# Prompt probabilities turned in two rounded products, output tiles in other banks, and the root in one activation

### Which function is being tuned?

```python
h = _rmsnorm(x, norm_pre)
proj = jnp.einsum('bld,dn->bln', h, w_in)
...
s = jnp.where(mask[None, :, None, None], s, -jnp.inf)
sink = ...
pr = jax.nn.softmax(jnp.concatenate([s, sink], axis=-1), axis=-1)[..., :-1]
o = jnp.einsum('bnkgts,bnskd->bntkgd', pr.astype(q.dtype), vb.astype(q.dtype))
...
yg = yg * lax.rsqrt(jnp.mean(yg * yg, axis=-1, keepdims=True) + EPS)
...
mix = jnp.einsum('bln,nd->bld', jnp.concatenate([y_ssd, y_att, y_sc], axis=-1), w_out)
x = x + _rmsnorm(mix, norm_post)
gate = jax.nn.sigmoid(jnp.einsum('bld,de->ble', x, ple_gate).astype(jnp.float32))
e = jnp.einsum('blp,pd->bld', p, ple_proj).astype(jnp.float32)
x = x + (gate * e).astype(x.dtype)
```

### What was edited?

- The four heads' prompt probabilities get a high part (`PR_HI`, fp32r, on ScalarE) and a rest (`PR_LO`, on VectorE) as they are scaled. TensorE multiplies both by a rounded identity, in place of one transpose each.
- The second output tile goes to the side bank `YO`. Output tiles 2 to 15 swap main banks, and the counts of fills follow.
- The reciprocal root starts from one activation, `Abs_reciprocal_sqrt`, in place of `Ln` and `Exp`; VectorE's refinement stays.

```diff
+        ID_R = probs.enter_context(nc.sbuf_tensor("id_rounded", [P, P], F32R))[:, :]
+        PR_HI = probs.enter_context(nc.sbuf_tensor("probs_hi", [P, 4 * 3 * P], F32R))...
+        PR_LO = probs.enter_context(nc.sbuf_tensor("probs_lo", [P, 4 * 3 * P], F32R))...
...
-        YB, YO = Bank("yb", 2, 4, 4, 1), Bank("yo", 3, 5, 2)
+        YB, YO = Bank("yb", 2, 4, 4, 1), Bank("yo", 3, 5, 3, 1)
...
         def fill(L, b, n):
-            return L * (GATE_F + KT // 2 - 1) + n + 1
+            return L * (GATE_F + KT // 2 - 1 - b) + n + 1
+
+        def out_bank(L, i):
+            if i == 1:
+                return YO.t, YO.free, YO.in_post(L, 0)
+            b = (i + 1) % 2 if i else 0
+            return MAIN[b], bank_free[b], fill(L, b, OUT_F + max(i - 1, 0) // 2)
...
 # TensorE
                         for c in range(3):
-                            last = tr(bk.t[:, c * P:c * P + P], PR[:, j, c * P:c * P + P], ID)
+                            mm(bk.t[:, c * P:c * P + P], PR_HI[:, j, c * P:c * P + P], ID_R, start=True, stop=False)
+                            last = mm(bk.t[:, c * P:c * P + P], PR_LO[:, j, c * P:c * P + P], ID_R, start=False, stop=True)
...
                         if k == 8:
+                            wait(prob_hi, it(L, g, 5, 4))
                             wait(att_prob, it(L, g))
...
 # out_pair
                         for m in range(2):
+                            bank, free, n = out_bank(L, m)
                             if part == 0 and k == 0:
-                                wait(bank_free[m], fill(L, m, OUT_F))
+                                wait(free, n)
...
 # ScalarE
             def rsqrt(bank, ready, inv, eps_col, warm=True):
                 if warm:
-                    fn(ONE[:, :], CST[:, C_ONE:C_ONE + 1], ACT.Ln)
+                    fn(ONE[:, :], CST[:, C_ONE:C_ONE + 1], ACT.Abs_reciprocal_sqrt)
                 act.wait_ge(bank.full, ready)
-                fn(RV[:, :], bank.t[:, 0:T], ACT.Ln, scale=inv, bias=CST[:, eps_col:eps_col + 1]).then_inc(norm_read, 1)
-                act.drain()
-                fn(RS[:, :], RV[:, :], ACT.Exp, scale=-0.5).then_inc(norm_ln, 1)
+                fn(RS[:, :], bank.t[:, 0:T], ACT.Abs_reciprocal_sqrt, scale=inv, bias=CST[:, eps_col:eps_col + 1]).then_inc(root_made, 1)
...
                         if k == 6:
+                            act.wait_ge(den_ready, it(L, g))
+                            for j in range(4):
+                                for c, (c0, c1) in enumerate(((0, P), (P, 3 * P))):
+                                    last = fn(PR_HI[:, j, c0:c1], PR[:, j, c0:c1], ACT.Copy, scale=DEN[:, 2 * j + c:2 * j + c + 1])
+                                last.then_inc(prob_hi, 1)
                             act.wait_ge(smp_max, it(L, g))
+                            fn(ID_R, ID, ACT.Copy).then_inc(prob_hi, 1)
...
 # VectorE
             def rsqrt(bank, n, inv, eps, meanwhile=None):
-                dve.wait_ge(norm_read, n)
-                ts(RA[:, :], bank.t[:, 0:T], -0.5 * inv, -0.5 * eps, ALU.mult, ALU.add)
                 if meanwhile is not None:
                     split_lo(meanwhile)
-                dve.wait_ge(norm_ln, n)
+                dve.wait_ge(root_made, n)
+                ts(RA[:, :], bank.t[:, 0:T], -0.5 * inv, -0.5 * eps, ALU.mult, ALU.add)
...
                         if k == 6:
                             wait_alone(dve, "dve", att_exp, it(L, g))
                             half_over_den(0, 8)
+                            ts(DEN[:, 0:8], DEN[:, 0:8], 0.5, None, ALU.mult).then_inc(den_ready, 1)
+                        if k == 7:
                             for j in range(4):
+                                dve.wait_ge(prob_hi, it(L, g, 5, j))
                                 for c, (c0, c1) in enumerate(((0, P), (P, 3 * P))):
-                                    last = ts(PR[:, j, c0:c1], PR[:, j, c0:c1], DEN[:, 2 * j + c:2 * j + c + 1], 0.5,
-                                              ALU.mult, ALU.mult)
+                                    last = stt(PR_LO[:, j, c0:c1], PR[:, j, c0:c1], DEN[:, 2 * j + c:2 * j + c + 1],
+                                               PR_HI[:, j, c0:c1].bitcast(F32), ALU.mult, ALU.subtract)
                             last.then_inc(att_prob, 1)
-                        if k == 7:
                             wait_alone(dve, "dve", smp_exp, it(L, g))
```

More of the change, by code:

```diff
@@ L197, in hybrid_step @@
         QS = cut(2 * T).rearrange("p (t n) -> p t n", n=T)
+        QZ_AT = at[0]
         QZ = cut(NB * NSM + 4 * NS)
         KCUR = cut(T)
+        PT_AT = at[0]
         KC = cut(NB * P)
@@ L223, in hybrid_step @@
         VT = cut(2 * 3 * P).rearrange("p (t n) -> p t n", t=2)
+        probs = ExitStack()
+        probs.enter_context(nc.sbuf_tensor("ahead_of_id", [P, QZ_AT], F32))
+        ID_R = probs.enter_context(nc.sbuf_tensor("id_rounded", [P, P], F32R))[:, :]
+        probs.enter_context(nc.sbuf_tensor("ahead_of_hi", [P, PT_AT - QZ_AT - P], F32))
+        PR_HI = probs.enter_context(nc.sbuf_tensor("probs_hi", [P, 4 * 3 * P], F32R))[:, :].rearrange("p (j n) -> p j n", j=4)
+        probs.enter_context(nc.sbuf_tensor("ahead_of_lo", [P, PR_AT - PT_AT - 4 * 3 * P], F32))
+        PR_LO = probs.enter_context(nc.sbuf_tensor("probs_lo", [P, 4 * 3 * P], F32R))[:, :].rearrange("p (j n) -> p j n", j=4)
+        probs.close()
         post = ctx.enter_context(ExitStack())
@@ L291, in hybrid_step @@
         ac_ready, ac_stored, dec_in = sem("ac_ready"), sem("ac_stored"), sem("dec_in")
-        norm_read, norm_ln = sem("norm_read"), sem("norm_ln")
+        root_made = sem("root_made")
         npre_in, npre_first, u_hi, u_lo = sem("npre_in"), sem("npre_first"), sem("u_hi"), sem("u_lo")
@@ L308, in hybrid_step @@
             sem(n) for n in ("att_max", "att_exp", "att_prob", "smp_max", "smp_exp", "smp_prob"))
+        den_ready, prob_hi = sem("den_ready"), sem("prob_hi")
         pt_ready, pts_ready, os_ready, att_done = (
@@ L815, in out_pair, with out_tile @@
                         for m in range(2):
+                            bank, free, n = out_bank(L, m)
                             if part == 0 and k == 0:
-                                wait(bank_free[m], fill(L, m, OUT_F))
+                                wait(free, n)
                             wait_half(u + m, k)
-                            last = product(MAIN[m][:, 0:T], u + m, k, hi, lo, k, part == 0 and k == 0, part == 1 and k == KT - 1)
+                            last = product(bank[:, 0:T], u + m, k, hi, lo, k, part == 0 and k == 0, part == 1 and k == KT - 1)
                             if k % 8 == 7:
                                 last.then_inc(halves_used, 1)
-                def out_tile(u, b, fb):
-                    wait(bank_free[b], fb)
+                def out_tile(u, i):
+                    bank, free, n = out_bank(L, i)
+                    wait(free, n)
                     for k in range(KT):
                         wait_half(u, k)
-                        last = product(MAIN[b][:, 0:T], u, k, HHI, HLO, k, k == 0, False)
+                        last = product(bank[:, 0:T], u, k, HHI, HLO, k, k == 0, False)
                         if k % 8 == 7:
@@ L831, in out_tile @@
                         wait_half(u + 1, k)
-                        last = product(MAIN[b][:, 0:T], u + 1, k, YHI, YLO, k, False, k == KT - 1)
+                        last = product(bank[:, 0:T], u + 1, k, YHI, YLO, k, False, k == KT - 1)
                         if k % 8 == 7:
@@ L837, in _ @@
                 out_pair(unit(L, OUT_U0 + 2), 1)
+                pe.sem_inc(YO.full, 1)
                 for mp in range(1, KT // 2):
                     for m in range(2):
-                        out_tile(L * LAYER_U + mp * 4 + (OUT_U0 + 2 * m), m, fill(L, m, OUT_F + mp))
+                        out_tile(L * LAYER_U + mp * 4 + (OUT_U0 + 2 * m), 2 * mp + m)
                         if mp == 1 and m == 0:
@@ L851, in _ @@
                         if bk in (0, 1):
-                            wait(bank_free[bk], fill(L, bk, E_F + n))
+                            wait(bank_free[bk], fill(L, bk, E_F - bk + n))
                             e, filled = MAIN[bk][:, 0:T], e_filled[bk]
@@ L870, in _ @@
                 for m in range(2):
-                    wait(bank_free[m], fill(L, m, GATE_F))
+                    wait(bank_free[m], fill(L, m, GATE_F - m))
                 wait(A0.free, A0.in_post(L, 2))
@@ L891, in _ @@
                 for i in range(4, KT):
-                    project(unit(L, GATE_U0 + i), i % 2, fill(L, i % 2, GATE_F + i // 2 - 1))
+                    project(unit(L, GATE_U0 + i), i % 2, fill(L, i % 2, GATE_F - i % 2 + i // 2 - 1))
         @block.scalar
@@ L1252, in keep_mix @@
                         act.wait_ge(state_stored, L * (G * 16) + (G * 16 + 16))
-                    fn(MSQ[m][:, :], MAIN[m][:, 0:T], ACT.Square).then_inc(mix_sq, 1)
+                    bank, free, _ = out_bank(L, i)
```

(5 more changed lines are left out.)

### Where does the old version spend its time?

One profiled execution on the slowest core, in us unless ns is written; L12 is line 12 of the kernel. 1 busy time (PEld: TensorE's weight loads), 2 busy tenths in 40 slices (PEclk: granted clock), 3 DMA queues, 4 the chain that ended last, 5 costly groups with the idle time before them and its releaser, 6 DMA issues.

```text
span 2021.6 us, 39083 instructions
## 1 busy us (share of the span) xinstructions
PE 2000.6 (99%) x15530; PEld 1950.8 (96%) x15530; DVE 1390.8 (69%) x2297; ACT 1100.3 (54%) x2126; POOL 83.5 (4%) x165
## 2 busy tenths in 40 slices
PE   8999999999999999999999999999999999999999
PEld 8999999999999999999999999999999999999999
DVE  8876866867876864458687767668668678644564
ACT  7656556456556633355465655565564565333532
POOL 1010000000000000000000100100000000000000
PEclk9999999999999999999999999999999999999999
DMA  7565664655565466556656546646646654655564
GB/s 241 167 210 182 212 200 157 204 191 165 169 226 174 137 205 205 179 175 202 193 160 198 192 149 200 214 134 212 202 154 203 191 166 153 221 178 179 162 212 136
DMA packets 121333, 374.70 MB, mean 185 GB/s; under 512 B 28832, under 2 KB 34736, under 8 KB 120000
## 3 DMA queue, kind: packets, MB, share of 16 engines
q1 hardware_dynamic: 113856, 344.82, 53.5%
q10 hardware_dynamic: 6288, 24.49, 3.0%
q0 software_dynamic: 1008, 2.90, 0.4%
HBM read 343.84 MB, written 32.08 MB: 186 GB/s over the span
## 4 chain that ended last, share of the span: by engine, by line
PE 93%; DVE 3%; DMA 1%; ACT 1%; DVEq 1%; issue 1%; ACTq 0%; SPq 0%
PE main L531 28%; PE main L533 27%; PE main L532 27%; DVE wlo L1371 1%; PE yo L689 1%; DVEq L1873 1%; PE yb L674 1%; PE a L674 1%; DVE y_or_x L1875 1%; DVE h_lo L1371 0%; DVE mix L1872 0%; DMA raw<-wts 0%; PE t L628 0%; PE t L796 0%; PE t L785 0%
## 5 line engine op out<-in xcount | busy, mean ns | idle before, releaser
L531 PE MATMUL main<-h_hi,whi 128*128 128x288 f32 x3728 | 1113.0, 299 | 10.4 <-DVEq L1676 3.1
L532 PE MATMUL main<-h_lo,whi 128*128 128x288 f32 x3728 | 1099.6, 295 | 0.0
L533 PE MATMUL main<-h_hi,wlo 128*128 128x288 f32 x3728 | 1096.7, 294 | 0.0
L1371 DVE TENSOR_TENSOR wlo<-raw,whi 128x1024 fp32r<-128x1024 f32 x568 | 690.4, 1222 | 328.5 <-ACT whi L906 312.9
L906 ACT ACTIVATE whi<-raw 128x1024 fp32r<-128x1024 f32 x568 | 578.6, 1053 | 274.6 <-DMA raw<-wts 160.4
L531 PEld LDWEIGHTS main<-h_hi,whi 128*128 128x128 f32 x3728 | 698.6, 187 | 25.5 <-issue 13.0
L532 PEld LDWEIGHTS main<-h_lo,whi 128*128 128x128 f32 x3728 | 699.8, 188 | 2.9 <-issue 1.9
L533 PEld LDWEIGHTS main<-h_hi,wlo 128*128 128x128 f32 x3728 | 701.8, 188 | 0.0
L531 PE MATMUL main<-yssd_hi,whi 128*128 128x288 f32 x640 | 189.4, 296 | 0.1
L532 PE MATMUL main<-yssd_lo,whi 128*128 128x288 f32 x640 | 189.5, 296 | 0.0
L533 PE MATMUL main<-yssd_hi,wlo 128*128 128x288 f32 x640 | 189.2, 296 | 0.0
(11 more groups left out here) (341 smaller groups left out, 1871.9 us busy)
## 6 DMA issues: line engine op xcount, KB each, us to landing
raw<-wts SPq DMA_DIRECT2D x568, 512.0 KB, 3.8
work<-s_t SPq DMA_DIRECT2D x32, 512.0 KB, 5.4
ssm_s<-work ACTq DMA_DIRECT2D x8, 2048.0 KB, 8.9
work<-steps SPq DMA_DIRECT2D x8, 864.0 KB, 5.8
y_or_x<-xs SPq DMA_DIRECT2D x16, 288.0 KB, 4.2
xs<-y_or_x ACTq DMA_DIRECT2D x6, 576.0 KB, 5.6
y_or_x<-x SPq DMA_DIRECT2D x4, 576.0 KB, 8.3
xs<-y_or_x POOLq DMA_DIRECT2D x4, 576.0 KB, 5.7
```

What stands on the lines that cost most here:

```text
L531: mm(out, w_hi, x_hi_, start=start, stop=False)
L532: mm(out, w_hi, x_lo_, start=False, stop=False)
L533: return mm(out, w_lo, x_hi_, start=False, stop=stop)
L1371: return tt(dst, raw, hi.bitcast(F32), ALU.subtract)
```

### What were the times without the change?

| | |
|---|---|
| time, median of 3 runs | 2022.37 us (2022.19 to 2022.83) |
| the profiled execution's own time | 2023.45 us |
| its span | 2021.6 us |
| TensorE products (PE) | 2000.6 us busy, 99%, 15530 of them |
| TensorE weight loads (PEld) | 1950.8 us busy |
| VectorE (DVE) | 1390.8 us busy, 69% |
| ScalarE (ACT) | 1100.3 us busy, 54% |
| granted TensorE clock | 0.999 |
| one half split, 128x1024: ScalarE (L906), VectorE (L1371) | 1053 ns, 1222 ns |

### What did the forecast say?

TensorE, busy 99% of the span, was taken to bound the kernel. Terms 13.5 - 7 + 2 = 8.5 us, less about 1 for the root: 2022.4 + 7.5 = 2030 us, range 2018 to 2037, 8 times in 10.

### What happened to the run time?

New time over old: 1.005, so close to no change.

The change took 2032.24 us, the median of 4 runs (2030.38 to 2036.88), beside 2022.6 us for the kernel before (2022.19 to 2023.83, 4 runs). The ratio is 1.005, with a 95% interval of 1.0036 to 1.0064: slower by half a per cent. The kernel before repeats within 1.6 us; the change spreads over 6.5 us. Its four runs had spans of 2028.3, 2030.2, 2030.2 and 2034.8 us, at mean granted clocks of 0.999, 0.998, 0.998 and 0.996. The profiled execution is the last of these, so its trace shows more time lost to a low clock than the median run has.

A forecast was written before the change was run, and what follows sets the result against it.

The forecast's parts named there:

- The premise on the transpose: Turning of prompt probabilities on TensorE: six transposes start 0.65 us before the next six, 0.109 us each, costing little today.
- The size of a product: Turning on TensorE: about 0.125 us per new product, 0.25 a pair against 0.109 before; 96 times, 13.5 us more.
- The side that would have made the change faster: Turning: weights load behind the product before, 128 columns stream in about 0.058 us; about 2016 us; chance of faster 0.13.
- The waits that were to go: TensorE's waits at output tiles and gate stage shrink, about -7 us; the layer change saves about 1 us more.
- the output tiles and the gate stage: Waits removed: second tile 3.1 us in both layers, third tile 1.8, ahead of gate stage most of 3.0; about -7 together.
- the shorter root at the layer change: Reciprocal root from one activation in place of two: about 1 us less at the layer change.
- The wait off TensorE: ScalarE copies, then VectorE subtractions, some 2 us each: about 1 us waiting in each layer's first group, 2 in all.

### Why was the prediction right, and where its terms were off?

**The cause of the slowdown.** Two products of the rounded type stand where one fp32 transpose stood, on an engine that is busy 99% of the span. A transpose costs 0.109 us from start to start and a new product 0.111 us, so 96 more of them cost 10.7 us. Measured: with the subtractions made early enough that nothing waits, the changed kernel took 2027.08 us, and with the turning taken back 2016.88 us. The difference is 10.2 us, and the profiles of these two kernels, product by product, drift apart by 1.34 us at each of the eight turnings, 10.7 us. With the new turning alone, the kernel before went from 2023.08 to 2037.24 us.

**The premise on the transpose was right.** The prediction read from the trace that six transposes of 128 x 128 fp32 blocks take 0.65 us, so there was nothing slow for the rounded type to speed up.

**The size of a product was a little off.** I put a new product at 0.125 us, between the 0.12 us of a narrow product with 128 weight columns and the 0.13 us of a 288-column one. It took 0.111 us, in every profile with this turning, where the clock was whole. The term was 13.5 us and measured 10.7. The side that would have made the change faster, 0.058 us each because only the 128 streamed columns count, is out: the kernel without the rest's product came out 13.6 us lower, where that price would give 5.6. The Trainium skill, page "TensorE: Matmul & The Clock Gate", section "LDWEIGHTS (loading the stationary operand)", puts a weight load at its columns divided by 1.2, in ns: 107 ns for 128 columns. The spacing measured here, 0.111 us for the rounded type and 0.109 for fp32 transposes, is near it. The profile's own records of these loads are longer, a median of 192 ns for the new products and 140 for the transposes; they overlap one another, so they show no price. That the load sets this spacing isn't shown by an experiment that changes the load; it is shown that the streamed columns alone don't.

**The waits that were to go went, worth 6.2 us, not 8.** I had 7 us for the output tiles and the gate stage, and about 1 more for the shorter root at the layer change. With the turning taken back the kernel took 2016.88 us beside 2023.08. The start of the same product in both traces says where. The first output tiles begin 1.83 us sooner in each layer, 0.58 us of it is given back to a wait for VectorE's rest of the second input half, and the third tile gains 0.88 us. The gate stage starts 1.3 us sooner in layer 1 and 1.5 in layer 2. That is 2 x (1.83 - 0.58 + 0.88) + 1.3 + 1.5 = 7.1 us, as I had it. The shorter root brought 0.3 us at the layer change instead of 1. Against that, early in layer 2 TensorE waits 1.5 us for ScalarE, behind a weight transfer that landed late, and behind this wait the clock is low for 3.4 us, another 1.7 us lost in that profile. In the profiles the four kernels with the new banks and root have that wait (1.1 to 2.2 us), and the two with the old ones don't. Why it comes with them is open.

**The wait off TensorE was sized right, partly by luck.** I expected about 1 us in the first group of each layer, from some 2 us of copies and 2 us of subtractions. TensorE waited 1.05 us twice. But the parts were undersized, they took 2.88 and 2.72 us, and I had not counted the weight split of 1.22 us ahead of the subtractions, nor the 1.24 us that VectorE idles before it. With the subtractions moved ahead of that split, the wait was gone. In the other groups the subtractions were done in time, in the last group of layer 2 by 1605.9 us for a turning at 1606.6.

**What the prediction missed: the clock.** In the profiled run TensorE's granted clock fell from 1.00 to 0.50, its lower level of 1.2 GHz, for 6.8 us right behind the wait and turning of layer 1, and for 3.4 us in layer 2, 5.1 us of time. Another 3.4 us of low clock early in layer 2 stand behind the wait that comes with the new banks and root, not with the turning. In the median run, what is left for the clock is about 3 us: the difference of 9.6 us, less 10.7 for products and 2.1 for waits, plus the 6.2 saved. The granted clocks agree with that size: 0.998 in the two middle runs beside 0.999 to 1.000 in the kernel before is, by an estimate, 2 to 4 us of 2030. With the wait removed by reordering, the clock stayed at 1.00 at the turnings and the kernel took 2027.08 us, 5.2 us less: 2.1 us for the wait, and 3.1 that are left for the clock, not all of it at the turnings. The Trainium skill, page "TensorE: Matmul & The Clock Gate", section "HAM oscillation — how this bites in real kernels", tells of a kernel that lost clock because TensorE idled 3 to 5 us for a DMA at every tile of its loop. Here much less idling went ahead of the fall, 1.05 us, so the trace doesn't bear out that only such long gaps cost clock.

**The sum.** 10.7 for products, 2.1 for waits and 3 for the clock, less 6.2, is 9.6 us. This is no check, because the 3 is what the other terms leave. I had 13.5 and 2, less 8. The product's price was too high, the saving too high, and the clock missing, and these errors nearly cancelled: 2030 us said, 2032.24 measured. The direction rested on the right mechanism; the closeness of the number is partly luck.

### What carries over to other kernels?

Before replacing an operation of TensorE by two of a cheaper type, read the distance between starts of the old one: here a 128 x 128 fp32 transpose took 0.109 us, no more than one product of the rounded type. Take the price of narrow products from starts, not from durations, and not from their streamed columns. When a chain over ScalarE and VectorE grows, look at what VectorE does while it waits for ScalarE: moving eight subtractions ahead of a split that wasn't urgent made the kernel 5.2 us faster, 2.1 us of it the wait itself.

### What I had not expected of the hardware

The clock fell behind short waits of TensorE, and not every time. At the turnings it fell only where a wait and 24 products came together. A wait of about 1.05 us followed by 24 products of 128 columns at 0.111 us brought the granted clock from 1.00 to 0.50 in both layers of the change, and in layer 1 of the kernel with the turning alone, but not in its layer 2. A wait of 1.06 us followed by twelve such products and the 288-column stream brought it down in neither layer, nor did 24 products with no wait before them. Early in layer 2, waits of 1.5 and 2.2 us were followed by a low clock, waits of 1.1 and 1.7 us were not. Near 28 us, behind a wait of 2.0 to 2.1 us that all six profiles have, it fell in four and not in two. These are single profiles, so how often each comes isn't known, nor what decides it. A low stretch lasted 3.4 us each time but one, which lasted 6.8.

The times show it as spread: runs of the change lie 6.5 us apart at mean clocks of 0.996 to 0.999. Yet the kernel with the turning alone, with the same waits and products, spread over 1.2 us in its four runs.
